# Grouped mixture of experts, fp32: experts taken in pairs on four column groups, summed on the chip

## The chip, the cores and the metric

One core of one Trainium2 chip runs one launch of the whole step. The metric is device microseconds (us) for the launch, the median of several runs. The names used below: TensorE (PE; its weight loads are PEld), VectorE (DVE), ScalarE (ACT), GpSimd (POOL), SyncE (SP, which only issues DMAs here).

## What is computed

Two layers of a transformer-like trunk on 128 context tokens and 256 latent tokens (384 rows of 1024 numbers). In each layer a combined projection, three head groups and an output projection come first; then a mixture of 16 experts, which is what the change is about:

```
aff = sigmoid(t @ w_router); sel = aff + b_router
# the best of 4 groups by the sum of its two best scores; its two best experts
gates = the two aff values, divided by their sum, 0 elsewhere
hid = silu(einsum('td,edf->tef', t, w_gate)) * einsum('td,edf->tef', t, w_up)
hid = hid * gates[..., None]
out = einsum('tef,efd->td', hid, w_down)         # E=16, d=1024, f=512
x   = x + gate2 * out
```

All of it is fp32. Each expert has 6 MB of weights, so a layer reads 96 MB of them. By the reference on its own inputs, the rows of the 16 experts are 31 36 31 48 32 38 43 21 82 64 90 42 35 49 68 58 in layer 0 and 70 65 65 58 35 29 46 14 39 41 42 38 71 37 75 43 in layer 1.

## The kernel before

Weights come from DRAM through `ring`, six seats of 128 x 2048 fp32 (1 MB each). SP issues one DMA a seat, in the fixed order of `ring_order`, and waits before each for whoever last used the seat (`left`). After the projections, the order holds the six slots of each expert: 0 and 1 are the gate weights (four chunks of 128 rows each), 2 and 3 the up weights, 4 and 5 the down weights. `STREAM` mixes them so that expert e+1's gate and up come before expert e's down.

For the experts a list of token rows is made on the chip. DVE compares each token's place in its expert with 1..128 (`hot`, L2391), giving a one-hot matrix of 128 slots per expert; PE multiplies it with the row numbers (`list_rows`, L1230); DVE turns the result into indices (`listed`, L2403 to L2408); POOL gathers the rows into `hg` with an indirect DMA (L796). One expert is one block of up to 128 rows.

Products run as three products of rounded parts, since PE takes the rounded type fp32r in one pass: ACT writes the high part of each weight slot (`split_high`, L1701), DVE the low part (`split_rest`, L2419), and PE sums high x high, high x low and low x high (`products`, L1270) with 512 columns each. The seat is free once DVE has made the low part; the parts lie in four buffers. The gathered rows are turned by PE (`turn_tokens`, L1262), split by ACT (L1707) and DVE (L2427); the hidden rows likewise (L1299, L1721, L2441). ACT applies silu (L1716), DVE multiplies with up (L2435).

The results of experts 0 to 12 are copied to `y` by ACT (L1732) and scattered by POOL to `y_rows` in DRAM (L810), which was cleared beforehand (three DMAs of 1 MB). At the end they are read back (`parts`, three DMAs of 1 MB), weighed, and brought into PSUM by a product with the identity (`add_most`, L1333). Only the last three experts are summed by PE with the turned one-hot matrix (`turn_hot`, `add_rows`, L1343), their rows times the gate as high and low part in `y_split`. `add_last` (L2570, L2573) multiplies with gate2 and adds to x.

PE's order per expert: gate(e+1), turn hidden(e), up(e+1), turn tokens(e+2), down(e). ACT and DVE have their own orders, written out by hand. `keep_busy` (L889) runs idle products while PE waits for the router. If an expert had more than 128 rows, `extra` would be over 0 and a slow loop would take the rest.

The modulation (`ada_products`, L1029) already runs fp32 products of a 128 x 32 stationary operand on the four column groups of the array, each with its own 512 moving columns, straight from the ring:

```
for i in range(4):
    mm = pe.matmul(bank[b][32 * i:32 * (i + 1), :], cond_p[:, s % 2 * 4 + i, at:at + 32], w[:, i, :], start=first, stop=last)
```

An fp32 product stands in the trace as two records (two passes each), an fp32r or bf16 product as one.

Of the kernel before, what the change touches and what calls it, by code (L numbers as in the profile page):

```python
# [9 lines left out]
ALU = mybir.AluOpType  # L10
# [3 lines left out]
P = 128  # L14
# [12 lines left out]
PASSES = -(-TOK // CAP)  # L27
EPS = 1e-6
# [11 lines left out]
RING, SLOT = 6, 2048  # L40
# [21 lines left out]
SPLIT = 4  # L62
# [30 lines left out]
STREAM = [(0, i) for i in range(4)]  # L93
for _e in range(1, NE):
    STREAM += [(_e, i) for i in range(4)] + [(_e - 1, 4), (_e - 1, 5)]
STREAM += [(NE - 1, 4), (NE - 1, 5)]


def ring_order():

    order = [(n, 2 * k + i) for n, k in FIRST_PAIRS for i in range(2)]
    for n in range(DEPTH):
# [10 lines left out]
        order += [(n, S_EXP + e * PER_EXPERT + i) for e, i in STREAM]  # L113
# [4 lines left out]
DVE_STEPS = 144  # L118
# [21 lines left out]
LISTS = [range(0, 2), range(2, 6), range(6, 10), range(10, 13), range(13, NE)]  # L140


LAST = 3
# [11 lines left out]
    gathered=16 * NE, hgT_hi_made=2 * NE, hidT_hi_made=NE,  # L155
    y_cleared=16 * TILES, parts_scaled=TILES, part_weighed=TILES,
    weighed=1, y_hi_made=2 * LAST,
# [4 lines left out]
BY_TURN = ("gathered",)  # L162
# [17 lines left out]
def psum_plan(n):  # L180
# [60 lines left out]
    for t in range(1, TILES):  # L241
        for p in range(OUT_PAIRS):
# [6 lines left out]
BANK_OF = {"G": 0, "U": 1, "T": 2, "Y0": 3, "Y1": 4, "X0": 5, "X1": 6, "list": 7, "turned0": 7, "turned1": 5, "turned2": 6,  # L249
           "A00": 3, "A01": 4, "A10": 2, "A11": 5, "A20": 6, "A21": 7}  # L250

BANK_OF_LAST = {"Y0": 0, "Y1": 1}


def expert_bank(key):
    return BANK_OF_LAST[key[0]] if key[0] in BANK_OF_LAST and key[1] == NE - 1 else BANK_OF[key[0]]


def expert_order():

    order = [("list", k) for k in range(len(LISTS))]
    order += [("X0", 0), ("X1", 0), ("G", 0), ("U", 0), ("X0", 1), ("X1", 1)]
    for e in range(NE):
        if e + 1 < NE:
            order += [("G", e + 1)]
        order += [("T", e)]
        if e + 1 < NE:
            order += [("U", e + 1)]
        if e + 2 < NE:
            order += [("X0", e + 2), ("X1", e + 2)]  # L270
        order += [("Y0", e), ("Y1", e)]
    order += [(f"turned{i}",) for i in range(LAST)]
    order += [(f"A{t}{q}",) for t in range(TILES) for q in range(2)]
    return order


def bank_uses():

    uses, count = {}, [0] * BANKS
    for n in range(DEPTH):  # L280

        around, i = BANKS - 1 if n == 0 else BANKS, 0
        for key in psum_plan(n):
            if key[0] == "group":
                b = BANKS - 1
            else:
                b, i = i % around, i + 1
            uses[(n, *key)] = b, count[b]
            count[b] += 1
        for key in expert_order():  # L290
            b = expert_bank(key)
            uses[(n, *key)] = b, count[b]
            count[b] += 1
    return uses

# [3 lines left out]
PLACE = {ns: q for q, ns in enumerate(RING_ORDER)}  # L299
AT = {es: j for j, es in enumerate(STREAM)}  # L300
assert len(RING_ORDER) == len(PLACE) == DEPTH * LAYER_SLOTS
# [10 lines left out]
def build(nc, wring, x_in, vec, rows, ckv_cache, kr_cache, nak_cache, nav_cache, cond, w_router,  # L312
          b_router, rope, shape_consts, na_bias, row_ids, no_token,
          y_prompt, y_sample, new_ckv, new_krope, new_nak, new_nav, h_rows, y_rows, tables, mod_dram):
    with ExitStack() as ctx:
# [10 lines left out]

        def split_turn(l, e, i):

            z = l.n * NE * PER_EXPERT + AT[(e, i)]
            return z % SPLIT, z // SPLIT  # L330

# [51 lines left out]
        row_v = ctx.enter_context(nc.sbuf_tensor("row_v", [P, TILES, NE, 3], BF16))  # L383
# [3 lines left out]
        gate_v = ctx.enter_context(nc.sbuf_tensor("gate_v", [P, TILES, LAST, 3], BF16))  # L387
        gate_slot = sb("gate_slot", P, LAST)
# [39 lines left out]
        gates = overlay("gates", F32, P, TILES, NE)  # L428
        y_at, h_at = (overlay(n, I32, P, PASSES * NE) for n in ("y_at", "h_at"))
        h_atf = overlay("h_atf", F32, P, 2, PASSES * NE)  # L430

        listed_f = overlay("listed_f", F32, P, 2 * LAST, 3)
        second, place1 = (overlay(n, F32, P, TILES * NE) for n in ("second", "place1"))
        iden_b = overlay("iden_b", BF16, P, P)
        chosen_b = overlay("chosen_b", BF16, P, TILES * NE)

# [2270 lines left out]
```

## Time and profile before

| what | us |
|---|---|
| median of 3 runs | 1151.82 (1149.64 to 1160.34) |
| span of the profiled execution | 1144.4 |
| median less span | 7.4 |
| PE busy in the span | 1083.0 |
| DVE busy | 877.6 |
| ACT busy | 702.2 |

The profile is of one execution. Its span runs from the first to the last recorded instruction; its own whole time is not given, and the 7.4 us are taken to lie around the span. Matmuls are pipelined, so a busy PE can be anything up to its peak: durations of records overlap, and the cost of one is read from the distance of starts.

### The profile page before, as it was taken

To read this page: it belongs to the slowest core of one execution; us is meant where nothing else is said; L and a number is where in the kernel's file an instruction comes from. 1 tells how busy PE (TensorE), PEld (TensorE's weight loads), DVE (VectorE), ACT (ScalarE), POOL (GpSimd) and SP (SyncE) were. 2 spreads that over 40 slices of the span, in tenths; PEclk is the share of its full clock that TensorE was granted. 3 is DMA by queue.
4 is the path that set the end of the run, shared out by engine and by line. 5 is a ranking of instruction groups with operands and counts; after the bars stand their busy time and mean duration, and the time that the engine had idled before them with its cause. 6 is when DMAs were issued, how large, how long until landed. Compare 5 with 4: busy or idle time off the path is not lost.

```text
span 1144.4 us, 14962 instructions
## 1 busy us (share of the span) xinstructions
PE 1083.0 (95%) x5668; PEld 860.5 (75%) x5668; DVE 877.6 (77%) x1075; ACT 702.2 (61%) x921; POOL 227.4 (20%) x212
## 2 busy tenths in 40 slices
PE   5899899999899999999999998989889999999996
PEld 1677556588778888888878976778878888888884
DVE  1358554574799999898976787875689999899894
ACT  2334265553387887887854347671278788887880
POOL 2200412011122221212101033201205121221100
PEclk9899899999999999999999999989899999999998
DMA  9767597854599999999961323113599999999971
GB/s 378 296 256 310 185 394 273 314 234 182 225 338 364 361 392 380 371 386 385 385 275 53 133 103 91 48 48 155 198 354 372 353 392 384 368 371 378 376 291 56
DMA packets 54266, 320.63 MB, mean 280 GB/s; under 512 B 11610, under 2 KB 11722, under 8 KB 19248
## 3 DMA queue, kind: packets, MB, share of 16 engines
q1 hardware_dynamic: 38448, 276.59, 62.8%
q0 software_dynamic: 15744, 43.05, 10.0%
q8 instruction: 47, 0.77, 0.3%
q14 instruction: 27, 0.22, 0.1%
HBM read 313.37 MB, written 25.44 MB: 296 GB/s over the span
## 4 chain that ended last, share of the span: by engine, by line
PE 75%; DVE 16%; ACT 3%; DMA 3%; issue 2%; POOL 1%; SPq 0%; DVEq 0%; POOLq 0%
PE bank L1270 39%; PE bank L899 6%; DVE w_lo L2419 5%; PE bank L1170 5%; PE bank L917 4%; PE bank L1029 3%; PE bank L882 3%; PE bank L960 2%; PE bank L1262 2%; DMA ring<-wring_dram 2%; PE bank L994 2%; PE bank L889 2%; DVE conv_acc L2174 1%; PE bank L1206 1%; PE bank L927 1%
## 5 line engine op out<-in xcount | busy, mean ns | idle before, releaser
L2419 DVE TENSOR_TENSOR w_lo<-ring,w_hi 128x2048 fp32r<-128x2048 f32 x192 | 436.7, 2290 | 39.4 <-ACT w_hi L1701 39.2
L1701 ACT CAST w_hi<-ring 128x2048 fp32r<-128x2048 f32 x192 | 367.9, 1921 | 35.0 <-PE bank L1270 34.9
L1270 PE MATMUL bank<-w_hi,hgT_hi 128*128 128x512 f32 x512 | 202.4, 395 | 6.6 <-issue 4.7
L1270 PE MATMUL bank<-w_hi,hgT_lo 128*128 128x512 f32 x512 | 200.0, 391 | 0.0
L1270 PE MATMUL bank<-w_lo,hgT_hi 128*128 128x512 f32 x512 | 199.7, 390 | 0.0
L810 POOL DMA_INDIRECT y_rows<-y,y_at x26 | 48.3, 1858 | 352.8 <-ACT y L1732 337.8
L1270 PEld LDWEIGHTS bank<-w_hi,hgT_hi 128*128 128x128 f32 x512 | 96.2, 188 | 27.3 <-issue 8.2
L1270 PEld LDWEIGHTS bank<-w_hi,hgT_lo 128*128 128x128 f32 x512 | 96.1, 188 | 20.3
L1270 PEld LDWEIGHTS bank<-w_lo,hgT_hi 128*128 128x128 f32 x512 | 96.2, 188 | 19.2
L1270 PE MATMUL bank<-w_hi,hidT_hi 128*128 128x512 f32 x256 | 102.3, 400 | 0.0
L1270 PE MATMUL bank<-w_hi,hidT_lo 128*128 128x512 f32 x256 | 100.2, 391 | 0.0
L1270 PE MATMUL bank<-w_lo,hidT_hi 128*128 128x512 f32 x256 | 100.1, 391 | 0.0
L796 POOL DMA_INDIRECT hg<-h_rows,h_at x32 | 74.3, 2322 | 54.3 <-PE bank L1262 27.5
L683 POOL TENSOR_TENSOR rstd<-ms,half 128x28 f32<-128x28 f32 (+3 forms) x10 | 32.7, 3275 | 231.7 <-DVE ms L1848 231.7
L1707 ACT CAST hgT_hi<-bank 128x512 fp32r<-128x512 f32 x64 | 34.5, 591 | 64.9 <-PE bank L1262 64.9
L2174 DVE SCALAR_TENSOR_TENSOR conv_acc<-conv_in,vecs,conv_acc 128x399 f32<-128x399 f32 x120 | 70.9, 633 | 2.1
L1029 PE MATMUL bank<-ring,cond_p 128*32 128x512 f32 x384 | 53.3, 675 | 17.5 <-DMA ring<-wring_dram 16.7
L899 PE MATMUL bank<-ring,hT 128*128 128x256 f32 x288 | 66.5, 392 | 2.7 <-DVE hT L1872 2.7
L899 PEld LDWEIGHTS bank<-ring,hT 128*128 128x128 f32 x288 | 56.3, 197 | 11.7 <-DVE hT L1872 3.0
L1966 DVE TENSOR_REDUCE rowmax<-bank 128x1 f32<-128x384 f32 (+1 forms) x56 | 24.8, 443 | 50.1 <-PE bank L960 48.3
L1270 PEld LDWEIGHTS bank<-w_hi,hidT_lo 128*128 128x128 f32 x256 | 48.0, 188 | 10.3
L1270 PEld LDWEIGHTS bank<-w_lo,hidT_hi 128*128 128x128 f32 x256 | 48.2, 188 | 9.4
(301 smaller groups left out, 1807.9 us busy)
## 6 DMA issues: line engine op xcount, KB each, us to landing
ring<-wring_dram SPq DMA_DIRECT2D x258, 1024.0 KB, 8.0
y_rows<-hg POOLq DMA_DIRECT2D x6, 1024.0 KB, 6.2
kT<-mod_dram POOLq DMA_DIRECT2D x4, 1024.0 KB, 8.4
late<-y_rows POOLq DMA_DIRECT2D x4, 1024.0 KB, 15.1
ring<-wring_dram SPq DMA_DIRECT2D x4, 832.0 KB, 11.1
h_rows<-h_tok POOLq DMA_DIRECT2D x6, 512.0 KB, 3.2
ring<-wring_dram SPq DMA_DIRECT2D x4, 640.0 KB, 10.5
bias<-na_bias_dram POOLq DMA_DIRECT2D x32, 64.0 KB, 7.0
```

The costliest lines, as they stand in the source:

```text
L796: pool.indirect_dma_start(hg[:, e % 2, :], None, h_rows[n], bass.IndirectOffsetOnAxis(ap=h_at[:, e:e + 1], axis=0), bounds_check=TOK - 1, ...
L810: pool.indirect_dma_start(y_rows[n], bass.IndirectOffsetOnAxis(ap=y_at[:, e:e + 1], axis=0), y[:, e % 2, :], None, bounds_check=2 * TOK - ...
L882: mm = pe.transpose(b[0:d, i * P:(i + 1) * P], part, iden[:])
L899: mm = pe.matmul(b[:, 0:n], hT[:, c, t * P:(t + 1) * P], w[:, c, :], start=(c == 0), stop=(c == KC - 1))
L917: mm = pe.matmul(b[:, 0:n], a, w, start=((c, k) == (0, 0)), stop=((c, k) == (KC - 1, 2)))
L1029: mm = pe.matmul(bank[b][32 * i:32 * (i + 1), :], cond_p[:, s % 2 * 4 + i, at:at + 32], w[:, i, :], start=first, stop=last)
L1170: mm = pe.matmul(b[:, :], a, w, start=((c, k) == (0, 0)), stop=((c, k) == (KC - 1, 2)))
L1270: mm = pe.matmul(b[:, :], a, w[m], start=(start and k == 0), stop=(stop and k == 2))
L1701: act.copy(w_hi[:, q, :], in_ring(l, expert_slot(e, i))).then_inc(hi_made[q], 1)
L1707: act.copy(hgT_hi[:, 4 * half:4 * half + 4, :].rearrange("p c n -> p (c n)"), b[:, :]) \
L2174: ins = dve.scalar_tensor_tensor(conv_acc[:, c, :], conv_in[:, c, k:k + C_OUT], tap, conv_acc[:, c, :], ALU.mult, ALU.add)
L2419: dve.tensor_tensor(w_lo[:, q, :], in_ring(l, expert_slot(e, i)), w_hi[:, q, :], ALU.subtract) \
```

## The change

Expert d and expert d+8 are a pair (a "duo", 8 in a layer). Each of the two has 64 slots of its own in blocks of 32, and 32 slots more go to the one with the larger count (`side`, known at run time). Five blocks of 32 rows: four run at once on the four column groups, each against the weights of its own expert, in plain fp32 from the ring; the fifth (second own block of expert d+8) is collected over four duos and runs as short products, its columns cut in four so that the four groups share it. Nothing is split. All results are summed by PE with turned one-hot products (`combine`), for all duos, so nothing is scattered or read back. A seat pair (2 MB, the same slot of both experts) is a step; it is free once PE has used it (`step_done`). `EXT` is 0: no seats beyond the six. If a smaller expert of a pair had over 64 rows, or a larger one over 96, `extra` would be over 0.

```diff
-STREAM = [(0, i) for i in range(4)]
...
+STREAM = [(0, i, k) for i in range(4) for k in range(2)]
+for _d in range(1, DUOS):
+    STREAM += [(_d, i, k) for i in range(4) for k in range(2)] + [(_d - 1, i, k) for i in (4, 5) for k in range(2)]
+STREAM += [(DUOS - 1, i, k) for i in (4, 5) for k in range(2)]
...
+BANK_OF = {"G": 0, "U": 1, "T": 2, "Y0": 3, "Y1": 4, "X": 5, "XB": 5, "gates": 5, "hot": 5, "rest_hot": 5, "C": 6, "list": 7, "GB": 7, "UB": 7, "YB": 7}
...
-            return once_split(Layer(n), *divmod(s - S_EXP, PER_EXPERT))
+            e, i = divmod(s - S_EXP, PER_EXPERT)
+            return sems["step_done"], nth(Layer(n), "step_done", STREAM.index((e % DUOS, i, e // DUOS)) // 2 + 1)
...
+                def four_blocks(b, turned, d, slot, r, cols, start, stop):
+                    fixed = [in_ring(l, expert_slot(d, slot, k))[:, cols] for k in range(2)]
+                    moving = (in_ring_side(l, d, slot, r, cols), fixed[0], fixed[0], fixed[1])
+                    for g in range(4):
+                        at = slice(QUARTER * g, QUARTER * (g + 1))
+                        mm = pe.matmul(b[at, :], turned[:, at], moving[g], start=start, stop=stop)
+                    return mm
...
+                    for c in range(4):
+                        kc = 4 * i + c
+                        for g in range(4):
+                            mm = pe.matmul(region(what + "B")[QUARTER * g:QUARTER * (g + 1), :], hgT_rest[:, kc, own],
+                                           w[:, 512 * c + P * g:512 * c + P * (g + 1)], start=(kc == 0), stop=(kc == KC - 1))
+                    mm.then_inc(sems["step_done"], 1)
...
+                def combine(d, t, q):
...
+                    for k in range(2):
+                        mm = pe.matmul(b[:, :], turned_hot[:, d % 2, t, :], y_split[:, k, 512 * q:512 * (q + 1)],
+                                       start=(with_rest is None and k == 0), stop=(k == 1))
...
+                for d in range(DUOS):
+                    given = 0
+                    if d + 1 < DUOS:
+                        r_next = which_side(d + 1)
+                        for i in range(2):
+                            gate_or_up(d + 1, "G", i, r_next)
+                            gate_or_up_rest(d + 1, "G", i)
+                            if d:
+                                combine(d - 1, *UNITS[given])
+                                given += 1
+                    turn_hidden(d)
+                    turn_hot(d)
+                    if d % BATCH == BATCH - 1:
+                        turn_rest_hot(d // BATCH)
+                    if d + 1 < DUOS:
+                        for i in range(2):
+                            gate_or_up(d + 1, "U", i, r_next)
+                            gate_or_up_rest(d + 1, "U", i)
+                            if d:
+                                combine(d - 1, *UNITS[given])
+                                given += 1
+                    if d + 2 < DUOS:
+                        turn_tokens(d + 2, 0)
+                        turn_tokens(d + 2, 1)
+                    if d + 2 == BATCH:
+                        turn_rest(1)
+                    while d and given < len(UNITS):
+                        combine(d - 1, *UNITS[given])
+                        given += 1
...
+                    down(d, 0, r)
+                    down_rest(d, 0)
+                    down_rest(d, 1)
+                    down(d, 1, r)
...
-                split_high(0, 0)
...
+                def y_high(d):
...
-                    dve.tensor_tensor(w_lo[:, q, :], in_ring(l, expert_slot(e, i)), w_hi[:, q, :], ALU.subtract) \
...
+                for d in range(DUOS):
+                    units = UNITS if d else []
+                    for t, q in units[:4]:
+                        add_rows(d - 1, t, q, "x_added")
+                    if d + 1 < DUOS:
+                        hidden(d + 1)
+                    for t, q in units[4:]:
+                        add_rows(d - 1, t, q, "x_added")
+                    if d == DUOS - 1:
+                        rest_low(1)
+                    y_low(d)
+                    if d == BATCH - 1:
+                        rest_low(0)
```

`gate_or_up` and `down` call `four_blocks` for each chunk: 4 chunks a step of gate or up, 2 chunks x 2 halves a step of down. `add_rows` on DVE is two operations of 128x512 like those of L2570 and L2573 before, now for six units of each duo; all six results pass through bank 6, one at a time (the last duo's through six banks). `slot_gates` makes the gate of every slot once a layer (120 small bf16 products). POOL gathers once a duo, and twice a layer for the collected blocks.

## Rows read from the trace of the kernel before

**Rows 1.** The page's engine line, whole span.

```profile
PE 1083.0 (95%) x5668; PEld 860.5 (75%) x5668; DVE 877.6 (77%) x1075; ACT 702.2 (61%) x921; POOL 227.4 (20%) x212
```

**Rows 2.** The page's costliest groups: busy us, mean ns | idle before.

```profile
L2419 DVE TENSOR_TENSOR w_lo<-ring,w_hi 128x2048 fp32r<-128x2048 f32 x192 | 436.7, 2290 | 39.4 <-ACT w_hi L1701 39.2
L1701 ACT CAST w_hi<-ring 128x2048 fp32r<-128x2048 f32 x192 | 367.9, 1921 | 35.0 <-PE bank L1270 34.9
```

**Rows 3.** Chain of waits, expert stages of both layers (start us, us, what).

```profile
302.03 11.17 PE bank L1270 x48
...
395.27 5.49 PE bank L1270 x24
401.63 10.94 PE bank L1270 x48
413.00 5.49 PE bank L1270 x24
...
581.75 8.27 PE bank L1270 x36
...
831.69 11.17 PE bank L1270 x48
...
1111.40 8.27 PE bank L1270 x36
```

**Rows 4.** Timeline 45:70: modulation products between full-width projection products.

```profile
50.59 3.64 PE L1029 MATMUL bank<-ring,cond_p 128*32 128x512 f32 x32
...
51.04 0.13 PEld L1029 LDWEIGHTS bank<-ring,cond_p 128*32 128x32 f32 x4 [0.30 <-issue]
51.47 0.13 PEld L1029 LDWEIGHTS bank<-ring,cond_p 128*32 128x32 f32 x4 [0.30 <-issue]
...
54.16 10.63 PE L899 MATMUL bank<-ring,hT 128*128 128x256 f32 x48
```

**Rows 5.** Groups of PEld by form: mean ns of one 32-column load.

```profile
L1029 PEld LDWEIGHTS bank<-ring,cond_p 128*32 128x32 f32 x384 | 10.5, 115 | 42.6 <-issue 24.6 <-DMA ring<-wring_dram 17.5
```

**Rows 6.** Timelines 270:325 and 560:615: start of a stage, short products and turns on PE.

```profile
292.47 0.21 DVE L2083 SCALAR_TENSOR_TENSOR place<-bank,chosen 128x48 f32<-128x48 f32 x1 [1.34 <-PE bank L1244]
...
292.79 1.03 DVE L2391 TENSOR_TENSOR one_hot<-shapes,place 128x384 bf16<-128x384 f32 x2
...
296.63 0.46 PE L1230 MATMUL bank<-row_v,one_hot 128*128 128x3 bf16 x12 [0.32 <-DVE one_hot L2391]
...
560.20 1.04 PE L1262 MATMUL bank<-shapes,hg 128*128 128x128 f32 x8
...
572.00 0.60 PE L1299 MATMUL bank<-shapes,sg 128*128 128x128 f32 x4
```

**Rows 7.** Timeline 1116:1145 and 470:492: last expert, final adds, one hidden product.

```profile
473.22 0.68 DVE L2435 TENSOR_TENSOR sg<-bank,sg 128x512 f32<-128x512 f32 x1
...
1119.27 0.40 PE L1270 MATMUL bank<-w_hi,hidT_lo 128*128 128x512 f32 x1
1119.80 1.41 DVE L2468 SCALAR_TENSOR_TENSOR y_split<-bank,gate_slot,y_split 128x512 fp32r<-128x512 f32 x2 [1.65 <-ACT y_split L1777]
1125.51 0.69 DVE L2570 TENSOR_TENSOR gated_sum<-bank,kT 128x512 f32<-128x512 f32 x1 [4.30 <-PE bank L1343]
1126.96 0.69 DVE L2570 TENSOR_TENSOR gated_sum<-bank,kT 128x512 f32<-128x512 f32 x1
1133.93 0.69 DVE L2573 TENSOR_TENSOR x<-x,gated_sum 128x512 f32<-128x512 f32 x1
```

**Rows 8.** Windows: PE, PEld, DVE, ACT, POOL busy, clock, DMA share, GB/s.

```profile
155.00:170.00 15.00, 13.36 (x98) 8.52 (x96) 13.57 (x29) 5.91 (x17) 4.81 (x1) 1.00 1.01 424
570.00:580.00 10.00, 10.00 (x48) 8.27 (x47) 10.00 (x9) 8.79 (x7) 0.00 (x0) 1.00 1.01 419
1030.00:1050.00 20.00, 20.00 (x97) 16.61 (x97) 18.39 (x12) 16.02 (x16) 5.01 (x3) 1.00 0.96 365
```

**Rows 9.** Tile ring, window 255:320: landing of its DMAs.

```profile
DMA to landing us min/median/max: 4.9/7.3/7.9
```

More of the change, by code:

```diff
@@ L259, in expert_order, with units_of @@
+def units_of(d):
+    return [("C", d, t, q) for t, q in UNITS]
 def expert_order():
     order = [("list", k) for k in range(len(LISTS))]
[L262 to L271, printed above, removed]
@@ new lines, in slot_gates @@
+                def slot_gates():
+                    pe.wait_ge(sems["gates_made"], nth(l, "gates_made", 1))
+                    pe.wait_ge(*once_free(l, ("gates",)))
+                    b = bank[bank_no(l, ("gates",))]
+                    for d in range(DUOS):
+                        for g, e in enumerate((NE + d, d, d, d + DUOS, d + DUOS)):
+                            part, at = (g, column(d)) if g < 4 else (d % BATCH, rest_column(d // BATCH))
+                            for t in range(TILES):
+                                mm = pe.matmul(b[QUARTER * part:QUARTER * (part + 1), 4 * at:4 * at + 3],
+                                               one_hot[:, d, t, QUARTER * g:QUARTER * (g + 1)], gate_v[:, t, e, :], start=(t == 0), stop=(t == TILES - 1))
+                    mm.then_inc(bank_full[bank_no(l, ("gates",))], 1)
@@ L2398, in listed @@
                     dve.wait_ge(*once_full(l, ("list", k)))
[L2399 to L2402 removed]
+                    ds, b_rest = LISTS[k]
+                    cols = slice(column(ds[0]), column(ds[-1]) + 1 + (b_rest is not None))
@@ new lines, in y_low @@
+                def y_low(d):
+                    for m in range(2):
+                        dve.wait_ge(sems["y_hi_made"], nth(l, "y_hi_made", 2 * d + m + 1))
+                        key, half = (f"Y{m}", d), slice(m * 512, (m + 1) * 512)
+                        dve.scalar_tensor_tensor(y_split[:, 1, half], bank[bank_no(l, key)][:, :], gate_slot[:, column(d):column(d) + 1],
+                                                 y_split[:, 0, half], ALU.mult, ALU.subtract).then_inc(bank_read[bank_no(l, key)], 1)
+                        dve.wait_ge(*once_read(l, key))
+                        dve.sem_inc(sems["y_lo_made"], 1)
@@ new lines, in _ @@
+                    done(dve.scalar_tensor_tensor(flag, columns[:], 1.0, chosen[:], ALU.add, ALU.mult))
+                    done(dve.tensor_reduce(top, by_tile(flag), AX, ALU.max))
+                    done(dve.tensor_tensor(by_tile(second[:]), by_tile(flag), last(top, NE), ALU.is_equal))
+                    done(dve.tensor_tensor(first, chosen[:], second[:], ALU.subtract))
+                    done(dve.tensor_tensor(by_tile(flag), by_tile(first), gates[:, :, 0:NE], ALU.mult))
+                    done(dve.tensor_reduce(gate[:, 0, :], by_tile(flag), AX, ALU.add))
@@ new lines, in _ @@
+                    done(dve.tensor_tensor(by_tile(flag), by_tile(second[:]), gates[:, :, 0:NE], ALU.mult))
+                    done(dve.tensor_reduce(gate[:, 1, :], by_tile(flag), AX, ALU.add))
+                    for k in range(2):
+                        es = slice(DUOS * k, DUOS * (k + 1))
+                        done(dve.tensor_copy(by_tile(place1[:])[:, :, es], block_place[:, :, :, 1 + 2 * k]))
+                        shared = side[:, 1 - k, :].unsqueeze(1).broadcast_to([P, TILES, DUOS])
+                        done(dve.scalar_tensor_tensor(by_tile(flag)[:, :, es], shared, float(SHARED - OWN), by_tile(place1[:])[:, :, es], ALU.mult, ALU.subtract))
```

1016 lines of the change are left out of this document (510 added, 506 removed).

## The prediction

> **What bounds the kernel now.** I read the engine line first: PE is busy 95% of the span, DVE 77%, ACT 61% [rows 1]. That alone says little, so I went to the costliest groups: the two halves of the weight split cost DVE 436.7 us and ACT 367.9 us, 192 slots each [rows 2]. If they were the bound, the change would be worth most of that. The chain of waits says they are not: through most of each stage it steps from one of PE's expert products to the next, one expert every 413.00 - 395.27 = 17.73 us, with 48 products in 10.94 us, 0.228 us each [rows 3]. An expert has 72 of them: 16.4 of its 17.73 us. So PE is the bound of both expert stages, and taking the split off DVE and ACT gives nothing of itself. From the first product to the last the stage lasts 581.75 + 8.27 - 302.03 = 288.0 us in layer 0 and 1111.40 + 8.27 - 831.69 = 288.0 us in layer 1 [rows 3]; a pair of experts costs 35.5 us. Windows last: DMA is over 95% busy there, so it is close behind [rows 8].
>
> **The long products.** The shape of the new ones, 128 x 32 stationary and 512 moving fp32 columns on four column groups, is in the trace: the modulation. Its four weight loads of one pass start at 51.04 and again at 51.47, and seven such steps in a row keep this distance: 0.43 us for half of a set of four, 0.86 us a set [rows 4]. A duo has 16 sets for gate and up and 8 for down: 24 x 0.86 = 20.6 us. The collected block's down products are 4 sets of 256 columns, half as long: 1.7 us.
>
> **The short products.** 16 sets a duo have 128 columns only. No row shows this. By columns a set is a quarter of 0.86, 0.215 us. By the dearer reading each half also waits for its weight load, 115 ns [rows 5]: 2 x (107 + 115) = 0.44 us. The nearest rows lie at the low end: four 32-column loads together take 0.13 us, that is they overlap [rows 4], and 12 pairs of load and tiny product start within 0.46 - 0.17 us, 27 ns a pair [rows 6], so 8 pairs a set are 0.22 us. I take 0.13 us a half, 0.27 a set: 4.3 us a duo.
>
> **The rest of PE's work in a duo.** Six units of two 512-column fp32r products: 12 x 0.228 = 2.7 us [rows 3]. Turns: eight of tokens 1.04 us, four of hidden rows 0.6 [rows 6], the one-hot's four some 0.3: 1.9 us. PE leaves the column groups for full-width work four times a duo; eight modulation halves (3.44 us) took 54.16 - 50.59 = 3.57 us to the next full-width product [rows 4], so 0.13 us a crossing, 0.26 there and back: 1.0 us. Last, a new wait. Units pass one bank. After the fourth, DVE's queue holds its multiply and add (1.45 us for the two with hand-over), then the hidden product (0.68, and a small one that I estimate at 0.3), and only then the fifth's multiply (0.69) [rows 7], after which PE may write the sixth: 3.4 us with hand-overs. PE has the tokens' turn and the fifth unit for 1.5 of them and waits 1.9 us, with both down steps queued behind. Sum of a middle duo: 20.6 + 1.7 + 4.3 + 2.7 + 1.9 + 1.0 + 1.9 = 34.1 us, with loose hand-overs 34.3, against 35.5.
>
> **A layer.** Start: four steps of gate and up, 4 x (3.44 + 1.08) = 18.1; the first collected rows' turn 1.0; the slots' gates, 120 x 0.027 = 3.3; next tokens and crossings 1.5: 24 us. Turn 0 of the loop has no units: 18.1 + 1.9 + 8.6 (down) + 0.5, and 0.8 because the second half of the tokens waits for ACT to empty the bank that both use (elsewhere hidden behind DVE's chain): 29.9. Six middle turns 205.8. Extras once a layer: the second collected turn with its waits 2.0, the collected one-hots at 1.6, the collected sum's 12 products 2.7: 6.3. Last turn: no gate or up to hide the units of duo 6, so they go at DVE's pace, 6 x 1.45, plus turns 1.8 and down 8.6: 19.1. In all 285.1 against 288.0: 2.9 us less.
>
> **The tail** gains more. Now 5.8 us pass between PE's last expert product (1119.67) and the first final multiply (1125.51), since the identity products and three sums come between [rows 7]. After the change it is a scaling, one low half (0.71 us) and four products: 2.4 us. The six final units go at DVE's 1.45 us either way. 3.4 us less, in both layers.
>
> **The head** I cost at nothing. Placing (DVE, 0.21 us an operation, L2083) grows by some eight small operations, 1.6 us; the first list has one comparison of 480 columns where it had two of 384 (1.03 us) [rows 6]; the low part of tokens and of the first weights, which came before the first product, goes. These cancel within 1 us. Lists, gates and the overflow test for later duos lie behind the 18 us of duo 0. If that cover were gone, DVE's some 10 us would show.
>
> **Weights with six seats.** A seat pair is now freed by PE's product and not by the split, so SP's wait is a new one; behind it every later load queues. The tightest case is the step after next: from the end of down's first step to gate's second of the following duo lie one down step (4.3), one gate step (4.5) and one unit (0.7): 9.5 us. A pair is 2.1 MB: 5.0 us at 419 GB/s [rows 8], and a 1 MB load alone lands in 4.9 us [rows 9], so about 2.4 us are fixed: 7.4 us. It lands 2 us early. In the mean a duo needs 12.6 MB of weights and 0.4 MB of gathered rows: 13.0 MB at 419 GB/s is 31.0 us, under 34.3. POOL's gather for duo d waits for the tokens of d-1 and has a whole duo's time. The scatters, clears and read-backs that go (some 9 MB a layer) only ease this. Next layer's weights get their seats later, but the last turn's 19 us cover the first of them.
>
> On this rate the trace and a page differ. 155 to 170 us and 570 to 580 us show 424 and 419 GB/s at full share [rows 8]. The Trainium skill, "DMA: Bandwidth & Descriptors", section Specifications, gives about 358 GB/s as the HBM limit of one core. By it a duo would need 13.0 / 0.358 = 36.3 us, an estimate from that page, and the change would be bound by weights; the trace disagrees, so the sum goes by the rows.
>
> **Sum.** 2 x (2.9 + 3.4) = 12.6 us less: span 1144.4 to 1131.8, and with the 7.4 us around it 1139. As the median less the span is the same 7.4, it is the median's forecast too. A measurement of this kernel tells about 1% from no change.
>
> **Rivals.**
> - *PE is cheaper than I think.* Short sets at 0.22, crossings at half, and most of the wait before down covered: 0.8 + 0.5 + 0.5 = 1.8 us a duo, 14 us a layer, 1111. For it: no row shows a loss at the short sets, and loads overlap. Against: DVE's chain is counted in rows. At 32.5 us a duo DMA must hold 400 GB/s.
> - *Short sets don't overlap load and product* (the slow side). At 0.44 us a set a duo gains 16 x 0.17 = 2.7 us, a layer 22: 1183. The place is the gate and up steps; it decides from 0.32 us a set on, where 16 x 0.05 us eats the 6.3 us of a layer. For it: each half has only 107 ns of columns for a load of 115 ns. Against: the overlapping loads.
> - *Crossings cost a whole record.* If PE emptied before each change of form, a crossing would be a record's 0.40 us [rows 7] and not 0.13: 8 x 0.27 = 2.2 us a duo, 17 a layer: 1173. Against it stands the 3.57 us above. The Trainium skill, "TensorEngine Tiling (Array Packing)", section Key Properties, says that changing the tiling mode drains the engine; the trace has only a small loss at one crossing.
> - *Weights bind.* The slowest steady window has 365 GB/s, with scatters among the loads [rows 8]: 35.6 us a duo, 1.3 more over seven duos, 9 a layer: 1157. Against: PE's wait would then overlap, and the scatters are gone.
> - *It doesn't do what it says.* Were a pair over its slots, the slow loop would run, 96 MB more a layer with nothing overlapped: at least 2 x 240 us at 419 GB/s. By the reference's counts the smaller of each pair has at most 46 rows (64 fit) and the larger at most 90 (96 fit).
>
> **How the numbers follow.** Main case 0.48 (1128 to 1150, half of it on either side of 1140); cheaper PE 0.22; weights 0.09; short sets 0.12; crossings 0.07; slow loop 0.02. Faster by over 1% (below 1140.3): 0.24 + 0.22 = 0.46. Within 1%: 0.24 + 0.09 = 0.33. Slower by over 1%: 0.21. The range 1104 to 1174 takes in the cheaper PE, the weights and the crossings, and leaves out the far ends of the first and most of the short sets.
>
> **What would show it.** Right: the stage of 285 us; long products' loads 0.43 us apart; short sets of eight records of 0.13 us; a wait of PE before down of about 2 us released by DVE; no wait for ring DMAs after the first duo; DMA share near 90%; first final multiply 2.4 us after the last product. Wrong: short sets near 0.4 us, PE waiting for ring DMAs in the middle duos, or gaps of 0.4 us at each unit.

## The result and the profile after

The changed kernel takes 1157.96 us (median, 1154.2 to 1164.8), the kernel before 1150.12 us beside it: ratio 1.0065, 95% interval 1.0042 to 1.0088. By the ratio it is 7.5 us slower, where 12.6 us less was forecast. The two profiled spans say the same: 1153.0 against 1144.4 us.

The page's engine line of the changed kernel, beside [rows 1], and its row of the granted clock over 40 slices:

```profile
PE 1034.5 (90%) x9300; PEld 620.2 (54%) x9300; DVE 506.1 (44%) x966; ACT 334.9 (29%) x749; POOL 118.3 (10%) x162
...
PEclk9899899998999999999989999989899999999977
```

PE is busy 48.5 us less, DVE 371.5 and ACT 367.3. So the work did get less, and the time still rose. What holds PE in the expert stages is read from its own waits, three lines of the changed kernel's list (us in total, times, longest):

```profile
PE bank L1444 <- DVE gated_sum L2571: 21.3, 22, 1.7
PE bank L1303 <- ACT hgT L1824: 10.7, 14, 0.8
PE bank L1321 <- DMA ring<-wring_dram: 6.3, 6, 1.8
```

For VectorE between row-summing units, for ScalarE between the halves of a turn, for weights. None is long, and they tell only part of it. The next table cuts each layer at four points of the two timelines: the first place product, the first gate product, the end of the last down product, the last addition to x.

| us | forecast | layer 0 | layer 1 |
|---|---|---|---|
| head: place product to first gate product | 0 | 9.97 to 13.29, +3.3 | 10.35 to 13.74, +3.4 |
| stage: to the end of the last down product | -2.9 | 287.99 to 289.79, +1.8 | 287.98 to 292.37, +4.4 |
| tail: to the last addition | -3.4 | 15.42 to 13.35, -2.1 | 14.95 to 12.31, -2.6 |

Together +8.2 us. Outside these parts the two profiles differ by -1.9 us ahead of them and +2.3 us at the end of the span. The place product of layer 0 came anywhere from 289.5 to 295.4 us in the profiles of the runs below, which do not touch what comes before it, so single microseconds there mean nothing. The same holds inside: where a run below leaves the head as it is, it took 13.2 to 14.3 us, and layer 1's stage took 288.5 and 288.9 us in two runs that hardly touch it (the third list after the first products, and the control). So some 3.5 of its 292.4 us belong to this one execution; 1.5 of them are a wait at the slots' gates (L1391) with nothing shown.

**A middle turn** is as forecast. Timeline of PE in the changed kernel (start us, us, engine, what, how often, idle time before it and what ended it):

```profile
340.21 1.06 PE L1351 MATMUL bank<-ring,hgT_rest 128*32 128x128 f32 x32
341.09 3.62 PE L1321 MATMUL bank<-ring,hgT 128*32 x32
...
402.61 3.64 PE L1321 MATMUL bank<-ring,hgT 128*32 x32
406.06 1.06 PE L1351 MATMUL bank<-ring,hgT_rest 128*32 128x128 f32 x32
407.05 0.73 PE L1444 MATMUL bank<-y_split,turned_hot 128*128 128x512 f32 x2
407.71 3.64 PE L1321 MATMUL bank<-ring,hgT 128*32 x32
...
486.17 0.63 PE L1303 MATMUL bank<-shapes,hg 128*128 128x128 f32 x4 [0.77 <-ACT hgT L1824]
486.55 0.71 PE L1444 MATMUL bank<-y_split,turned_hot 128*128 128x512 f32 x2
488.29 0.72 PE L1444 MATMUL bank<-y_split,turned_hot 128*128 128x512 f32 x2 [1.02 <-DVE gated_sum L2571]
488.94 3.64 PE L1321 MATMUL bank<-ring,hidT 128*32 x32
492.40 1.91 PE L1423 MATMUL bank<-ring,hidT_rest 128*32 128x256 f32 x32
494.12 3.62 PE L1321 MATMUL bank<-ring,hidT 128*32 x32
```

Read starts against starts, since the records overlap. Four long sets take 406.06 - 402.61 = 3.45 us (0.86 a set). Four short sets take 0.88 us where another set follows (341.09 - 340.21) and 0.99 where a unit does. The collected block's down product takes 1.72 us.

**The last turn** is not. Same timeline, the units of duo 6 and duo 7's down product:

```profile
574.70 0.73 PE L1444 MATMUL bank<-y_split,turned_hot 128*128 128x512 f32 x2 [0.86 <-DVE gated_sum L2571]
576.29 1.22 PE L1444 MATMUL bank<-y_split,turned_hot 128*128 128x512 f32 x2 [0.86 <-DVE gated_sum L2571]
578.37 1.22 PE L1444 MATMUL bank<-y_split,turned_hot 128*128 128x512 f32 x2 [0.85 <-DVE gated_sum L2571]
580.44 1.22 PE L1444 MATMUL bank<-y_split,turned_hot 128*128 128x512 f32 x2 [0.85 <-DVE gated_sum L2571]
581.59 5.84 PE L1321 MATMUL bank<-ring,hidT 128*32 x32
587.26 1.90 PE L1423 MATMUL bank<-ring,hidT_rest 128*32 128x256 f32 x32
588.98 3.61 PE L1321 MATMUL bank<-ring,hidT 128*32 x32
```

From the fourth unit on the same two products have records of 1.22 us instead of 0.73, and the four long sets behind them, 32 records, take 5.67 us (587.26 - 581.59) in the first half of the down product; the same four take 3.61 in the second. A thing that takes longer with nothing to wait for points to the clock; the windows of the changed kernel (stretch, length, busy us and count of PE, PEld, DVE, ACT, POOL, granted clock, DMA share, GB/s) show it:

```profile
571.00:576.00 5.00, 2.51 (x18) 1.09 (x18) 3.40 (x6) 0.71 (x2) 0.00 (x0) 0.98 1.02 418
576.00:588.00 12.00, 10.00 (x54) 3.38 (x58) 5.08 (x8) 0.00 (x0) 0.00 (x0) 0.58 0.08 31
588.00:594.00 6.00, 5.12 (x58) 1.64 (x50) 1.95 (x2) 3.97 (x7) 0.00 (x0) 1.00 0.75 272
```

0.58 over these twelve microseconds is the lower of the two levels (1.2 against 2.4 GHz, share 0.5) for most of them. Ahead of the fall PE had been half idle (2.51 of 5 us busy), waiting 0.8 us for VectorE after every unit; the clock rose once the down product had run. Layer 1 does the same (units of 1.22 us from the second on, 5.68 us for the down record), and so does duo 6's down product after a wait of 1.74 us (5.08 and 5.34 us). The Trainium skill describes the like in "TensorE: Matmul & The Clock Gate", section "A second HAM failure mode: psum-queue depth-cycling": short idle times between groups of products, while PSUM banks go round, can be enough to send the clock down and up. The trace agrees, with idle times of 0.78 to 0.86 us, here at a single bank.

**The head.** The timeline of PE shows the lower level once more:

```profile
289.51 0.17 PE L1286 MATMUL bank<-chosen_b,earlier 128*128 128x16 bf16 x1
...
297.71 0.45 PE L1271 MATMUL bank<-row_v,one_hot 128*128 128x2 bf16 x12 [2.78 <-DVE one_hot L2513]
298.09 0.26 PE L1277 MATMUL bank<-row_v,one_hot 128*32 128x2 bf16 x12
298.28 2.83 PE L929 MATMUL bank<-shapes 128*128 128x128 f32 x16
300.90 1.92 PE L1303 MATMUL bank<-shapes,hg 128*128 128x128 f32 x8
302.80 3.64 PE L1321 MATMUL bank<-ring,hgT 128*32 x32
```

PE waits 2.78 us for the third list's one-hot rows, then fills time with idle products (L929, 2.83 us where the same count took 2.03; the granted clock from 297.5 to 303 us was 0.69), and only then turns the first rows, which POOL had asked for at 293.56 us and which land in about 4.5 us: 298.1. Before, the turn came 7.2 and 8.3 us after the place product, now 11.4 and 11.9. Timeline of PE in the kernel before:

```profile
292.06 0.17 PE L1244 MATMUL bank<-chosen_b,earlier 128*128 128x16 bf16 x1
...
299.27 1.09 PE L1262 MATMUL bank<-shapes,hg 128*128 128x128 f32 x8 [0.29 <-DMA hg<-h_rows,h_at]
```

**The tail.** VectorE at the end of layer 1, beside [rows 7]:

```profile
1128.10 1.28 DVE L2563 SCALAR_TENSOR_TENSOR rest_split<-y_rest,gate_slot,rest_split 128x1024 fp32r<-128x1024 f32 x1 [8.69 <-ACT rest_split L1862]
1129.30 1.64 DVE L2556 SCALAR_TENSOR_TENSOR y_split<-bank,gate_slot,y_split 128x512 fp32r<-128x512 f32 x2
1132.29 0.69 DVE L2571 TENSOR_TENSOR gated_sum<-bank,kT 128x512 f32<-128x512 f32 x1 [1.35 <-issue]
```

The last down product ends at 1128.65, the first final multiply starts 3.6 us later (3.8 in layer 0), not 2.4: the collected rows' low half stands ahead of the tokens', and 1.35 us pass on VectorE between the last split and the multiply in which it waits for nothing shown, where it reads the count of extra passes and branches.

### The profile page after: what moved, and what is told of

Same layout as the page of the kernel before. It is cut to its first block and busy times, and to the rows that moved or that the text cites. A ratio compares the mean times of both kernels' runs of the same rounds, so it can differ in the third digit from the quotient of the medians.

```text
span 1153.0 us, 22055 instructions
## 1 busy us (share of the span) xinstructions
PE 1034.5 (90%) x9300; PEld 620.2 (54%) x9300; DVE 506.1 (44%) x966; ACT 334.9 (29%) x749; POOL 118.3 (10%) x162
## 5 line engine op out<-in xcount | busy, mean ns | idle before, releaser
L1321 PE MATMUL bank<-ring,hgT 128*32 128x512 f32 (+1 forms) x2048 | 234.2, 596 | 7.0 <-DMA ring<-wring_dram 6.0
L2571 DVE TENSOR_TENSOR gated_sum<-bank,kT 128x512 f32<-128x512 f32 x96 | 66.3, 691 | 209.6 <-PE bank L1444 206.7
L1321 PEld LDWEIGHTS bank<-ring,hgT 128*32 128x32 f32 x2048 | 64.1, 110 | 141.0 <-issue 139.6
L1321 PE MATMUL bank<-ring,hidT 128*32 128x512 f32 (+1 forms) x1024 | 123.5, 625 | 0.4 <-DMA ring<-wring_dram 0.3
L1444 PE MATMUL bank<-y_split,turned_hot 128*128 128x512 f32 x192 | 71.8, 457 | 21.3 <-DVE gated_sum L2571 21.3
L1351 PEld LDWEIGHTS bank<-ring,hgT_rest 128*32 128x32 f32 x2048 | 59.5, 110 | 37.0 <-issue 36.9
L1321 PEld LDWEIGHTS bank<-ring,hidT 128*32 128x32 f32 x1024 | 33.6, 115 | 72.3 <-issue 69.6
L1351 PE MATMUL bank<-ring,hgT_rest 128*32 128x128 f32 x2048 | 68.4, 273 | 0.7 <-ACT hgT_rest L1824 0.7
L2574 DVE TENSOR_TENSOR x<-x,gated_sum 128x512 f32<-128x512 f32 x96 | 66.4, 692 | 3.3
L1069 PE MATMUL bank<-ring,cond_p 128*32 128x512 f32 x384 | 51.8, 656 | 17.7 <-DMA ring<-wring_dram 16.9
L939 PEld LDWEIGHTS bank<-ring,hT 128*128 128x128 f32 x288 | 56.8, 199 | 11.2 <-DVE hT L1975 2.3
L843 POOL DMA_INDIRECT hg<-h_rows,h_at x20 | 20.7, 1036 | 389.6 <-PE bank L1303 366.9
L1000 PE MATMUL bank<-kT,qT 96*128 96x128 f32 (+3 forms) x144 | 44.3, 444 | 0.2 <-ACT probsT L1685 0.2
```

Of the source, the lines that this page charges most:

```text
L939: mm = pe.matmul(b[:, 0:n], hT[:, c, t * P:(t + 1) * P], w[:, c, :], start=(c == 0), stop=(c == KC - 1))
L1000: mm = pe.matmul(b[:, 0:hi - lo], qT[0:d, s, h, t * P:(t + 1) * P], kT[0:d, s, h, lo:hi], start=True, stop=True)
L1321: mm = pe.matmul(b[at, :], turned[:, at], moving[g], start=start, stop=stop)
L1351: mm = pe.matmul(region(what + "B")[QUARTER * g:QUARTER * (g + 1), :], hgT_rest[:, kc, own], w[:, 512 * c + P * g:512 * c + P * (g + 1)], ...
L1444: mm = pe.matmul(b[:, :], turned_hot[:, d % 2, t, :], y_split[:, k, 512 * q:512 * (q + 1)], start=(with_rest is None and k == 0), stop=(k ...
L2571: dve.tensor_tensor(gated_sum[:], bank[bank_no(l, key)][:, :], G[:, min(t, 1), cols], ALU.mult) \
```

## The experiments

Theories: **A**, the clock falls where PE is thinly fed. **B**, weights come late with six seats. **C**, VectorE's pace in a single bank costs the time by itself. **D**, the order of the lists holds the first turn back. All ratios are to the kernel before; the changed kernel's is 1.0065.

**Fillers in the last two turns**

```diff
                     while d and given < len(UNITS):
                         combine(d - 1, *UNITS[given])
                         given += 1
+                        if d >= DUOS - 2 and given < len(UNITS):
+                            keep_busy(l, ("C", DUOS - 1, *UNITS[0]), 6 if d == DUOS - 2 and given == len(UNITS) - 1 else 3)
```

> Only change against the changed kernel: while TensorE waits for VectorE between the six row-summing units of the last turn (and between the last three of the turn before), it multiplies the identity into bank 0, three products a gap, six in the longest. The fillers fit in the gaps (0.85 us and 1.74 us idle at the full clock; eight such products took 2.03 us). Theory A (the clock falls because TensorE is thinly used there, and the products behind run at the lower level): the unit records stay at 0.73 us instead of 1.22, units come every 1.59 us instead of 2.07, the first four sets of the last down product take 3.6 us instead of 5.84 and 5.68 and those of the turn before 3.6 instead of 5.08 and 5.34: 5 to 6 us a layer, 10 to 12 in all, so 1146 to 1148 us, ratio to the kernel before 0.996 to 0.999. Theory C (VectorE's pace alone costs the time, the clock does not matter): 0, or a little slower, ratio 1.006 to 1.008. Theory B (weights arrive late): 0.

Measured: 1148.93 us, ratio 0.9981 (0.9945 to 1.0017). Its timeline of PE, and the window of the same work:

```profile
580.67 0.73 PE L1444 MATMUL bank<-y_split,turned_hot 128*128 128x512 f32 x2 [0.19 <-DVE gated_sum L2573]
581.24 0.83 PE L929 MATMUL bank<-shapes 128*128 128x128 f32 x6
582.26 0.73 PE L1444 MATMUL bank<-y_split,turned_hot 128*128 128x512 f32 x2 [0.18 <-DVE gated_sum L2573]
...
584.50 3.64 PE L1321 MATMUL bank<-ring,hidT 128*32 x32
```

```profile
581.00:588.00 7.00, 6.63 (x54) 3.35 (x56) 4.50 (x7) 0.00 (x0) 0.00 (x0) 1.00 0.05 20
```

The products are useless, the units still come at VectorE's pace (1.59 us apart), and yet the kernel is some 9 us faster (9.0 by the medians, 9.7 by the ratios, inside what A expected of the ratio): the clock stays at its upper level. From duo 7's first up product (544.74 and 1079.75 us) to the last down product's end the changed kernel needs 47.85 and 48.90 us, this one 42.74 and 42.76. Three other runs leave these turns as they are (the control, the third list moved, two seats more); there the same stretch took 47.5 to 49.0 us, in either layer. A is shown, at 5.1 and 6.1 us a layer; C alone allowed nothing here.

**The control: the same fillers in earlier turns**

```diff
+                        if d < DUOS - 2 and given < len(UNITS):
+                            keep_busy(l, ("T", d + 1), 3)
```

> A control: the same three idle products between units, but in the turns ahead of the last two (between the last two units, in the wait of 1.0 us), where the granted clock is full already, into bank 2. Theory A (fillers help by the clock alone): no change against the changed kernel, ratio 1.004 to 1.009, and the low stretches of the last turns stay (unit records of 1.22 us, 5.1 and 5.8 us for the four sets behind). If fillers help by something else (TensorE being kept from sleeping at a wait, say), the same gain per gap appears here, 0.3 us or more in each of ten gaps.

Measured: 1157.39 us, ratio 1.0042 (1.0012 to 1.0072), the last turn's low stretch as before (583.95 us to 594.93 for the down product). Where the clock is full already, fillers give nothing that the interval could show, as A has it.

**Units of the last turn round three banks**

```diff
         return LAST_BANKS[UNITS.index(key[2:])]
+    if key[0] == "C" and key[1] == DUOS - 2:
+        return (6, 0, 1)[UNITS.index(key[2:]) % 3]
```

> Only change against the changed kernel: the six units of the last turn go round three PSUM banks (6, 0, 1, of which 0 and 1 have been read by then) instead of one, so TensorE does not wait for VectorE between the first three, and later ones wait for a bank given up three units before. Theory C (waiting for VectorE is what costs) with theory A (and the clock falls while it waits): the six units take some 5 to 6 us instead of 10 to 11 (from the first unit's start to the last down product's start: 10.0 and 11.0 us), and the last down product runs at the full clock, 2.1 us less: 6 to 8 us a layer, 12 to 16 in all, so 1142 to 1146 us, ratio 0.993 to 0.996. Theory A without C, fall of the clock unchanged by it: 4 us a layer. Theory B (weights late): the last down product would then wait for its load and nothing is won; the trace shows no load under way after about 578 us, so 0 is not expected.

Measured: 1145.25 us, ratio 0.9959 (0.9923 to 0.9995). PE's timeline in layer 0:

```profile
573.17 2.25 PE L1446 MATMUL bank<-y_split,turned_hot 128*128 128x512 f32 x8
576.14 0.73 PE L1446 MATMUL bank<-y_split,turned_hot 128*128 128x512 f32 x2 [0.72 <-DVE gated_sum L2573]
577.59 0.74 PE L1446 MATMUL bank<-y_split,turned_hot 128*128 128x512 f32 x2 [0.72 <-DVE gated_sum L2573]
578.26 5.33 PE L1323 MATMUL bank<-ring,hidT 128*32 x32
```

The units take 5.1 us instead of 10.0, as expected, and the stage is 283.5 and 286.2 us: 6.2 less in each layer. But the half of the expectation that lay with the clock failed: the down product still runs partly at the lower level (5.33 us), after the two waits that are left. So the wait for VectorE costs by itself too: from the first unit to the down product this run takes 5.1 us, the run with fillers, at the upper clock but at VectorE's pace, 8.5 (575.97 to 584.50). C holds beside A.

**The third list after the first products**

```diff
                 list_rows(1)
-                list_rows(2)
-                keep_busy(l, ("X", 0, 0), IDLE_GATHER)
+                keep_busy(l, ("X", 0, 0), 12)
...
                 gate_or_up(0, "G", 0, r)
+                list_rows(2)
                 turn_rest(0)
```

> Only change against the changed kernel: the third list of rows is formed after the first products of the first duo instead of before the first rows are turned, and the idle products ahead of that turn follow the second list (12 instead of 8). Theory D (the first turn stands behind the third list, whose one-hot rows VectorE finishes 2.78 us later, and behind the idle products that follow it at the lower clock, while the rows themselves have long landed): the first turn starts at about 298.3 us instead of 300.9, and runs 1.04 to 1.1 us instead of 1.92, so the first gate product starts 2.5 to 3.4 us earlier in each layer, and all that follows moves with it: 5 to 7 us in all, 1151 to 1153 us, ratio 1.000 to 1.002. Theory B (the weights set the pace at the stage's start): the products wait for the weights that much longer and the time stays, ratio 1.006.

Measured: 1149.38 us, ratio 0.9987 (0.9946 to 1.0027). Timeline of PE:

```profile
297.83 2.94 PE L929 MATMUL bank<-shapes 128*128 128x128 f32 x24
300.67 1.09 PE L1302 MATMUL bank<-shapes,hg 128*128 128x128 f32 x8
302.26 3.64 PE L1320 MATMUL bank<-ring,hgT 128*32 x32 [0.49 <-ACT hgT L1824]
```

The turn takes 1.09 us, and the first gate product comes 9.79 and 10.57 us after the place product: 3.5 and 3.2 us of the head are back, to within 0.2 us of the kernel before. D is shown. The times fell by some 2 us more than the head gave, and more than was expected; the interval is wide enough for that. The edit moves the list and the idle products together, so what each of them cost is not told apart.

**Two seats more**

```diff
-RING, EXT, SLOT = 6, 0, 2048
+RING, EXT, SLOT = 6, 2, 2048
```

> Only change against the changed kernel: two seats more (eight instead of six) for expert weights, outside the ring, in memory that the attention no longer uses. Theory B (six seats are too few, weights arrive late): TensorE's waits for weights, 4.0 us in the first layer and 2.6 in the second, go, and as the loads run ahead the time falls by 4 to 7 us, 1151 to 1154 us, ratio 1.000 to 1.003. Theories A, C and D (clock, VectorE's pace, order of the lists): the waits for weights stand at the stage's start alone and at most 3 to 4 us of them come back in both layers together, 1154 to 1158, ratio 1.003 to 1.006; the low stretches of the clock in the last turn stay as they are.

Measured: 1150.41 us, ratio 0.9993 (0.9962 to 1.0023). PE waits for no expert weights any more, in either layer; the stage is 286.07 and 286.27 us, 3.7 and 6.1 less, where those waits had been 4.0 and 2.6. In layer 1 the changed kernel's profile also had 1.9 us in which PE waited for nothing shown (L1391, L1321), which this one has not; against the 288.9 us of the control, layer 1 gains 2.6. The time lies a little below the range of B. B is right as far as the waits reach, which is little in the middle: two of layer 0's three, 3.4 of 4.0 us, lie ahead of 358 us.

**Three edits together**

The diffs of the three runs above, and one bank more:

```diff
+    if key[0] == "C" and key[1] == DUOS - 3:
+        return (6, 6, 6, 6, 5, 6)[UNITS.index(key[2:])]
```

> Three edits of the runs before together (third list after the first products, two seats more, the last turn's units round banks 6, 0, 1), and the fifth unit of the turn before in bank 5. If the three causes are separate (head 3.5 us a layer from the place product to the first gate product; seats 3.7 to 6.1 a layer within the stage; units 6.2 a layer) they add: some 14 us a layer less the part that the seats' run shared with noise, 24 to 28 us below the changed kernel, 1130 to 1134 us, ratio 0.983 to 0.987. The place product to the end of the last down product would take 289 to 292 us in each layer instead of 303.1 and 306.1. If they are one cause seen three times (for instance time that TensorE's clock gives and takes), the sum is no better than the best of them, 1145 us, ratio 0.996.

Measured: 1124.46 us, ratio 0.977 (0.972 to 0.982). That is 34 us below the changed kernel by the ratios, more than the 24 to 28 expected. From the place product to the last down product's end 286.0 us in both layers, 17.1 and 20.1 less than after the change. The single runs give 3.5 + 6.2 + 3.7 = 13.4 and 3.2 + 6.2 + 6.1 = 15.5, so the three are not one cause seen three times; in layer 1 all three are taken against the one long stage of the changed kernel, so its sum is rough. The rest, 3.7 and 4.6, goes with the fifth unit of duo 5 in a bank of its own. That edit was not run alone, but the stretch that it touches, from duo 7's first up product to the start of the last turn, takes 20.7 us in both layers, against 24.9 with three banks alone and 24.5 and 24.6 with eight seats alone; 1.7 of the gain is the clock in duo 6's down product (3.64 us against 5.34). The last down product, behind the same waits in both layers, ran at the upper level in layer 0 and partly at the lower in layer 1:

```profile
569.02 3.64 PE L1324 MATMUL bank<-ring,hidT 128*32 x32
...
1083.31 5.32 PE L1324 MATMUL bank<-ring,hidT 128*32 x32
```

**Units between the halves of a turn**

```diff
                         turn_tokens(d + 2, 0)
+                        if d:
+                            combine(d - 1, *UNITS[given])
+                            given += 1
                         turn_tokens(d + 2, 1)
```

with `hidden(d + 1)` after all six `add_rows` on VectorE.

> Only change against the changed kernel: in each middle turn the fifth row-summing unit stands between the two halves of the next rows' turn, so that each covers the other's wait (0.77 us for ScalarE, about 1.0 us for VectorE), and VectorE multiplies the next hidden rows after its six additions instead of after four. If these waits are on the path: 1.8 us in each of five turns, and the wait of 1.74 us in the turn before the last is shorter by the hidden rows' product: 9 to 11 us a layer, 18 to 22 in all, 1136 to 1140 us, ratio 0.988 to 0.992. Theory B (six seats): the weights then come too late, TensorE's waits for them rise from 6.7 us in all to 15 or more, and 5 to 10 us are won, ratio 0.998 to 1.002.

Measured: 1143.28 us, ratio 0.9932 (0.9901 to 0.9964), a little less gain than expected. Its waits of PE:

```profile
PE bank L1444 <- DVE gated_sum L2574: 17.7, 28, 0.9
PE bank L1303 <- ACT hgT L1827: 3.1, 4, 0.8
PE bank L1321 <- DMA ring<-wring_dram: 3.4, 5, 1.5
```

ScalarE's wait went from 10.7 to 3.1 us; VectorE's only from 21.3 to 17.7, since the last turn keeps its own. The stage is 282.7 and 282.8 us. Weights did not come later, so they were not the bound of the middle turns.

**All of it, and a shorter tail**

```diff
+                    if d == DUOS - 1:
+                        down_rest(d, 0)
+                        down_rest(d, 1)
+                        down(d, 0, r)
+                        down(d, 1, r)
...
                     if d == DUOS - 1:
+                        dve.wait_ge(extra_known, n + 1)
+                        extra = dve.value_load(extra_i[0:1, 0:1], min_val=0, max_val=PASSES)
                         rest_low(1)
```

and `turn_rest_hot` after two units (last turn) or after the up products (turn 3); with all edits of the two runs above.

> The edits of the two runs beside it together; the turned one-hot rows of the collected rows are formed after other products instead of right behind their bank's reader (0.95 us at two places of a layer); and in the last turn the collected rows go through the down product first, so that their sums are split before the last products end, and VectorE reads the count of extra passes before its last splits instead of after (1.35 and 1.05 us idle there). If all causes stand side by side: 24 to 28 us, 14 to 22 us and 4 to 6 us below the changed kernel, 1104 to 1114 us, ratio 0.961 to 0.970. If the weights become the bound, the stage stops at the rate of its transfers: 96 loads of 1 MB in a layer less the eight that are there at its start, at 5 us for two, 220 us and the start's and the end's part, which is still below; no stop above 1104 us is expected from them.

Measured: 1106.2 us, ratio 0.9615 (0.9563 to 0.9667): faster than both kernels. PE's timeline in the last turn of layer 0, and one of its waits:

```profile
559.07 1.94 PE L1447 MATMUL bank<-y_split,turned_hot 128*128 128x512 f32 x6
561.73 0.74 PE L1447 MATMUL bank<-y_split,turned_hot 128*128 128x512 f32 x2 [0.72 <-DVE gated_sum L2589]
...
564.14 3.62 PE L1324 MATMUL bank<-ring,hidT 128*32 x32
```

```profile
PE bank L1447 <- DVE gated_sum L2589: 6.4, 14, 0.7
```

In both layers the down product runs at the upper level without a filler; ahead of it two waits are left in the last turn, of 0.2 and 0.7 us. That this is the reason fits theory A, and was not tested apart. The stages are 270.0 and 268.6 us, 18 and 19 below the kernel before, the tails 11.6 and 11.0.

**Six and ten seats in that kernel**

```diff
-RING, EXT, SLOT = 6, 2, 2048
+RING, EXT, SLOT = 6, 0, 2048
```

> The kernel of the run with all edits, but with the changed kernel's own six seats. Theory B (the seats matter all the more once TensorE is quicker): the waits for weights come back, 6 to 15 us in both layers together, 1112 to 1121 us, ratio 0.967 to 0.975. If the seats' worth was the start of the stage alone: 2 to 4 us a layer, 1110 to 1114 us, ratio 0.965 to 0.969.

```diff
-RING, EXT, SLOT = 6, 2, 2048
+RING, EXT, SLOT = 6, 4, 2048
```

> The kernel of the run with all edits, with ten seats instead of eight. With eight seats TensorE waited for no expert weights in the profiled execution, so two more can give nothing: ratio 0.959 to 0.964, 1103 to 1109 us. If loads that start sooner take bandwidth from the gathers at the stage's head, the first turn of rows comes later by up to 3 us a layer: ratio up to 0.967.

Measured: six seats 1113.36 us, 0.968 (0.9652 to 0.9708), with waits for weights of 3.6 and 2.5 us; this lies in both expectations and does not tell them apart, but the waits did not grow with the quicker PE. Ten seats 1111.19 us, 0.9664 (0.9636 to 0.9692): inside the second reading, but the interval overlaps that of eight seats (0.9563 to 0.9667), so by the times alone ten are not shown to be slower. The profiles differ: PE's first turns wait for their gathered rows, 0.2 and 0.4 us with eight seats, 3.7 us in both layers together with ten:

```profile
PE bank L1306 <- DMA hg<-h_rows,h_at: 3.7, 2, 2.1
```

With ten, the loads of weights run on through the gathers (373 GB/s from 285 to 305 us, against 263 with eight), and the first gather of layer 0 takes 5.8 us to land instead of 4.4. That the loads hold the gathers up is argued from this, not shown: with six seats PE waited 1.1 us for gathered rows in layer 1, with only 67 GB/s around them (812 to 820 us).

## Why the prediction was wrong

Its view of what bounds the kernel held: the splits' removal gave nothing of itself, and PE's products set the pace. What it said of the products held as well. The measured 1158 us lies beyond its main case (1128 to 1150), and the cause that decided is none that its rivals name.

- *Long sets*, 0.86 us: 0.86. *Collected down product*, 1.7: 1.72. *Short sets*, 0.27: 0.22, the low end of its bounds, 0.8 us a duo cheaper. The two rivals on the slow side fall with this: short sets do overlap load and product, and a crossing costs about 0.11 us into full width (0.99 - 0.88) and 0.20 back (407.71 - 407.05 less two products of 0.228), against 0.13 forecast and 0.40 feared. The Trainium skill ("TensorEngine Tiling (Array Packing)", section "Key Properties") has a change of tiling mode drain TensorE; the trace agrees in so far as each crossing shows a loss, of that size.
- *The new wait before down*, 1.9 us: 0.77 + 1.02 = 1.8. Only the 1.02 are released by VectorE; the 0.77, for ScalarE between the halves of the turn, lie inside the same chain of VectorE, as the forecast had it ("elsewhere hidden behind DVE's chain"). *Middle duo*, 34.3 us: 497.56 - 463.06 = 34.5.
- *The last turn*, "they go at DVE's pace, 6 x 1.45, plus turns 1.8 and down 8.6: 19.1": **this step failed.** It took 569.39 to 592.59 = 23.2 us, and 24.0 in layer 1. Pace and products were counted right: with fillers, which leave the pace as it is, it took 19.5 us in both layers (573.77 to 593.31). What was not counted is that the products were costed at the clock of a packed PE, while the step itself empties PE by half for ten microseconds. Duo 6's down product lost another 1.5 to 1.7 us the same way. With the fillers the stage is 285.2 and 284.4 us; the forecast was 285.1. That they agree so closely is partly luck: weights that came late, 4 and 2 us, and short sets that were cheaper, some 6, hide each other in it.
- *The head*, "I cost at nothing ... these cancel within 1 us": **the second step that failed**, +3.3 and +3.4 us. It counted instructions on VectorE and not where PE's queue has the first turn: behind the third list and the idle products after it. "Lists, gates and the overflow test for later duos lie behind the 18 us of duo 0" was untrue of that list until the run that moved it there.
- *The tail*, 3.4 us less: 2.1 and 2.6. The collected rows' low half and the 1.35 us of VectorE were left out.
- *Six seats*, "no wait for ring DMAs after the first duo", and nothing for them in the sum: a smaller miss, 4.0 and 2.6 us. Of the 4.0 in layer 0, 1.8 us is inside the first duo, 1.6 at the start of the next turn, 0.6 later. The rival "weights bind" gave 1157 us, almost the measured time, but by another cause: DMA at 365 GB/s through all middle turns. Those waits did not happen, and with eight seats and the clock's loss still in it the kernel takes 1150 us. That the rival's number was close is luck.

The forecast span was 21.2 us too short. The clock of the last two turns is 11.2 of it, the head 6.7, the tail 2.1 (6.8 us promised, 4.7 kept). The remainder of 1.2 us is within what the ends of two profiles differ by.

## What to carry to other kernels

When a change leaves an engine's products cheaper but strings some of them on another engine's pace, cost the products behind that stretch at both levels of the clock: the timeline shows the lower one as equal work with longer records, and a few idle products tell the two causes apart in one run. A single bank that two engines hand to and fro is a wait per use, and worth a second bank wherever one has already been read. In a head, follow the first instruction that matters along its own queue and ask what stands ahead of it that nobody needs yet.

## What was not expected of the hardware

Idle products with no use made the kernel some 9 us faster. In the last turn the clock fell among waits of 0.8 to 1.0 us between product pairs: in layer 0 after four of them, in layer 1 after two. It also fell, in the run with three banks, behind single waits of 0.96 and twice 0.72 us around denser work, while the waits of 0.77 and 1.0 us in each middle turn, between long packed stretches, left it at 1.00. Close to the edge the same program goes either way: with the three edits together those waits of 0.96, 0.72 and 0.71 us left the down product at 3.64 us in layer 0 and made it 5.32 in layer 1, and with units between the halves of a turn two waits of 0.85 us left duo 6's down product at 3.64 us in layer 0 and made it 5.34 in layer 1. From eight seats to ten the median rose from 1106.2 to 1111.2 us, though the two intervals overlap; what the profiles show is a longer wait for the small gathers that the stage starts with.
